# Two statements exchanged in ScalarE's loop over the eight groups of a state-space mixer

## The edit

In ScalarE's program the two statements at the end of the loop's body change places: the split of the group's result and its squares (`columns_of`) now stand ahead of the conversion of the next output tile (`take`). VectorE's program is not touched; there `columns_of(g)` already stands ahead of `take`.

```diff
@@ -1435,8 +1435,8 @@
                 if g < 7:
                     decays(g + 1)
                     x_rows(g + 1)
+                columns_of(g)
                 take("yout", g, hold=1)
-                columns_of(g)
             ple_load(0)
             high(2, 0, 0)
             high(2, 0, 1)
```

## What the kernel has to compute

```python
def ssd_mixer(h, w_in, conv_w, conv_b, dt_bias, a_log, d_skip, norm_g, w_out):
    proj = h @ w_in
    z, xbc, dt_raw = jnp.split(proj, [SSD_D_INNER, SSD_D_INNER + SSD_CONV_DIM], axis=-1)
    xbc = jax.nn.silu(centred_depthwise_conv(xbc, conv_w, conv_b))
...
    y_fwd = ssd_scan(xs, dt[:, :, 0], a[0], grp(b_f), grp(c_f))
    y_bwd = flip(ssd_scan(flip(xs), flip(dt[:, :, 1]), a[1], flip(grp(b_b)), flip(grp(c_b))))
    y = (y_fwd + y_bwd + xs * d_skip[:, None]).reshape(bsz, seqlen, SSD_D_INNER)
    y = rmsnorm(y * jax.nn.silu(z), norm_g)
    return y @ w_out

def first_block(...):
    h = x
    for i in range(DEPTH):
        h = h + 0.5 * swiglu(rmsnorm(h, ffn1_norm[i]), ffn1_w_gu[i], ffn1_w_down[i])
        hn = rmsnorm(h, mix_norm[i])
        if i % N_MIXERS == 0:
            h = h + ssd_mixer(hn, ...)
        else:
            h = h + neighbourhood_attention(hn, ...)
        h = h + 0.5 * swiglu(rmsnorm(h, ffn2_norm[i]), ffn2_w_gu[i], ffn2_w_down[i])
...
```

## Where the time went without the edit

| what | value |
|---|---|
| time, median of 3 (lowest to highest) | 1778.45 us (1777.93 to 1781.33) |
| the profiled execution: time, span | 1778.45 us, 1776.7 us |
| busy: TensorE, VectorE, ScalarE, GpSimd | 97%, 61%, 50%, 7% of the span |
| chain that ended last, by engine | TensorE 92%, VectorE 5%, ScalarE 1%, issue 1% |

### Profiler output for the unedited kernel

How to read it: one execution, slowest core, us unless ns; L and a number is a source line. 1 busy time by engine, 2 the same in 40 slices (tenths; PEclk the granted TensorE clock), 3 DMA queues, 4 the chain that set the end, 5 groups by cost and what they waited for, 6 DMA issues and landing times.

```text
span 1776.7 us, 23181 instructions
## 1 busy us (share of the span) xinstructions
PE 1726.2 (97%) x9432; PEld 1462.7 (82%) x9432; DVE 1080.1 (61%) x1432; ACT 887.2 (50%) x1227; POOL 117.6 (7%) x85
## 2 busy tenths in 40 slices
PE   6999899997899999999999999999999999999998
PEld 5888799996778888888888678888889888888886
DVE  4554577979976554755446766555655455566643
ACT  4443456656555444644445656444553544555432
POOL 0000000000000000000002510000000334200000
PEclk9999999998999999999999999999999999999999
DMA  8665476765436656496554326555565432456552
GB/s 258 190 189 178 136 206 180 201 193 144 135 104 211 190 178 199 148 257 207 179 177 172 124 72 190 182 185 189 183 194 152 136 96 96 131 166 206 173 189 71
DMA packets 244073, 300.58 MB, mean 169 GB/s; under 512 B 9344, under 2 KB 175616, under 8 KB 243968
## 3 DMA queue, kind: packets, MB, share of 16 engines
q1 hardware_dynamic: 238608, 289.78, 51.7%
q10 hardware_dynamic: 5360, 9.32, 2.1%
HBM read 297.96 MB, written 1.11 MB: 168 GB/s over the span
## 4 chain that ended last, share of the span: by engine, by line
PE 92%; DVE 5%; ACT 1%; issue 1%; DMA 0%; POOL 0%; SPq 0%; DVEq 0%; ACTq 0%
PE bank L506 88%; PE bank L509 4%; DVE EW L1848 1%; DVE EW L1640 1%; DVE wlo L1640 1%; DMA h<-in_x 0%; DVE yhl L1643 0%; ACT whi L1179 0%; DVE xTs L1643 0%; DVE xTs L1640 0%; ACT hThi L1179 0%; ACT EW L1176 0%; ACT yhl L1179 0%; ACT xn L1176 0%; DVE bc L1643 0%
## 5 line engine op out<-in xcount | busy, mean ns | idle before, releaser
L1640 DVE TENSOR_TENSOR wlo<-raw,whi 128x2048 fp32r<-128x2048 f32 (+2 forms) x272 | 593.1, 2186 | 333.2 <-ACT whi L1179 333.2
L1179 ACT ACTIVATE whi<-raw 128x2048 fp32r<-128x2048 f32 (+2 forms) x284 | 518.0, 1831 | 264.1 <-PE bank L506 258.3
L506 PE MATMUL bank<-whi,hThi 128*128 128x512 f32 x1072 | 426.8, 398 | 3.3 <-DVE wlo L1640 2.5
L506 PE MATMUL bank<-wlo,hThi 128*128 128x512 f32 x1072 | 418.9, 391 | 0.0
L506 PE MATMUL bank<-whi,hTlo 128*128 128x512 f32 x1072 | 404.4, 392 | 0.0
L506 PE MATMUL bank<-hThi,whi 128*128 128x256 f32 (+1 forms) x912 | 261.6, 287 | 1.4 <-ACT hThi L1179 0.8
L506 PE MATMUL bank<-hTlo,whi 128*128 128x256 f32 (+1 forms) x912 | 258.5, 283 | 0.0
L506 PE MATMUL bank<-hThi,wlo 128*128 128x256 f32 (+1 forms) x912 | 258.3, 283 | 0.0
L506 PEld LDWEIGHTS bank<-whi,hThi 128*128 128x128 f32 x1072 | 202.4, 189 | 46.6 <-issue 3.6
L506 PEld LDWEIGHTS bank<-whi,hTlo 128*128 128x128 f32 x1072 | 202.1, 189 | 44.2 <-DVE hTlo L1643 1.3
L506 PEld LDWEIGHTS bank<-wlo,hThi 128*128 128x128 f32 x1072 | 202.5, 189 | 40.4 <-DVE wlo L1640 0.4
(11 more groups left out here) (200 smaller groups left out, 1974.3 us busy)
## 6 DMA issues: line engine op xcount, KB each, us to landing
raw<-in_ffn_w_gu SPq DMA_DIRECT2D x172, 512.0 KB, 4.9
raw<-in_ffn_w_down SPq DMA_DIRECT2D x40, 1024.0 KB, 5.1
raw<-in_w_in SPq DMA_DIRECT2D x30, 1024.0 KB, 5.2
raw<-in_ssd_w_in SPq DMA_DIRECT2D x16, 1024.0 KB, 5.6
raw<-in_ssd_w_in SPq DMA_DIRECT2D x32, 512.0 KB, 5.4
raw<-in_w_up SPq DMA_DIRECT2D x16, 1024.0 KB, 5.4
raw<-in_w_down SPq DMA_DIRECT2D x16, 1024.0 KB, 5.0
raw<-in_na_w_qkv SPq DMA_DIRECT2D x12, 1024.0 KB, 5.1
```

The source lines that it names most:

```text
L506: return T.e.matmul(out, lhsT, rhs, start=start, stop=stop, skip_group_check=skip)
L1179: return e.activation(out, in_, ACT.Identity, **kw)
L1640: return e.tensor_tensor(out, a, b, op)
```

## Expected

VectorE was taken to set the loop's pace up to group 5, TensorE after that. Five waits of 1.9 us (9.5 us) plus 0.3 us for signals gave 1788.2 us, range 1784.5 to 1791.5 us.

## Measured

New time over old: 1.0055, so slower.

The changed kernel takes 1789.59 us (median; 1788.02 to 1790.8) against 1779.37 us (1777.93 to 1781.33) for the kernel before, over four runs of each: a ratio of 1.0055, with a 95% interval of 1.0042 to 1.0067. By this ratio it is slower by 9.8 us, and by 7.5 to 11.9 us over the interval; the medians lie 10.2 us apart. The profiled spans are 1788.0 and 1776.7 us.

The account below looks back on a forecast made before the run.

Parts of the forecast that it names:

- ScalarE's conversion in front delayed nothing, so taking it away starts nothing sooner: ScalarE, loop: `whi` fills 2.71 us of waiting for VectorE's gated result, so `columns_of` ahead of it cannot start `yhl` sooner.
- VectorE would wait about 1.9 us for the late conversion: VectorE, before `wlo`: the 1.90 us `whi`, now behind splits and square, is ready at about 450.9 us, delaying VectorE's queue.
- The 0.3 us that the prediction added for the signal between the engines: Loop, groups 1 to 5: 0.3 us for the signal from engine to engine, added to the 9.5 us of waits.
- Five groups pay and the last two do not: Loop: `wlo` stands on the chain in groups 1 to 5, costing 9.5 us; TensorE paces groups 6 and 7, costing nothing.
- ScalarE's exponentials of the next group wait for VectorE anyway: ScalarE, loop: the next group's exponentials wait for VectorE in any case; no separate size was given.
- TensorE's longer gaps could lower its clock and add a few microseconds where it takes over: TensorE, where it takes over: longer gaps could lower its granted clock, adding a few microseconds; the range's upper end.
- The other outcome that it named, that ScalarE's earlier readiness would make the wait good: Loop: earlier split or exponentials keep the period at 13.55 us, the time at 1778.5 us; chance of no change 0.04.

## Afterwards

### Why the prediction was right

The cause of the loss, outright: in five of the eight groups VectorE, which sets the pace there, waits 1.84 us for ScalarE's conversion of the next weight tile (`whi`), from which VectorE's own conversion (`wlo`) is made, and the time from one group to the next goes from 13.55 to 15.48 us. Five times 1.93 us is 9.65 us; the chain that ended last shows 9.64 us in the loop, and the times a loss of 9.8 us (7.5 to 11.9 us). With the changed order kept on ScalarE and VectorE's own conversion moved 4.1 us later in its program, the wait was gone in these five groups and the kernel took 1778.34 us, ratio 0.9998 (0.9989 to 1.0007) to the kernel before.

- *ScalarE's conversion in front delayed nothing, so taking it away starts nothing sooner.* Right. ScalarE waited 2.71 us for VectorE's gated result before the change and 4.51 us after it, and VectorE's wait for ScalarE's half of the split stayed at 0.39 us.
- *VectorE would wait about 1.9 us for the late conversion.* Right: `wlo` comes 1.93 us later in each of the five groups, 1.84 us of wait and 0.09 us by which the waiting `wlo` lies longer on the chain (2.29 against 2.20 us), since it no longer overlaps the instruction ahead of it. The 0.3 us that the prediction added for the signal between the engines rested on no row: from the end of `whi` to the start of `wlo` the chain shows 0.02 to 0.03 us, so 0.1 to 0.15 us in five groups. With the conversion placed ahead of the square instead of behind it, the wait was 1.32 us and the loop lost 7.02 us: the loss follows the wait.
- *Five groups pay and the last two do not.* Right. With the exchange in the last two groups alone, VectorE waited 1.84 and 0.98 us there, and the kernel took 1778.48 us, ratio 0.9998 (0.9988 to 1.0007). The longer wait came out of the 3.49 us for which VectorE had waited for TensorE before; 1.56 us of that were left.
- *ScalarE's exponentials of the next group wait for VectorE anyway.* Right in what it was needed for, not to the letter. The first four do not wait for VectorE: they follow straight behind ScalarE's own work, 1.34 us after the start of the split before the change and 3.14 us after it. The next one does wait for VectorE, 2.09 us before and 2.22 us after. The late start cost nothing: in these five groups VectorE waited for no exponential, and with `wlo` moved they began just as late, 3.15 us, in a kernel that lost nothing.
- *TensorE's longer gaps could lower its clock and add a few microseconds where it takes over.* Its condition came true and its cost did not. In the loop of the changed kernel the granted clock does fall in some groups (last section), but TensorE has time to spare there; in the stretch that it sets itself, from 510.38 us, the clock is 1.00 and the length 22.71 us, against 22.73 us before. The prediction gave no reason why the cost should stay away, so this is luck in part: the gap in front of that stretch was one of the shorter, 1.89 us, while behind each of the two gaps of 3.46 us the clock fell to 0.50. A group at the lower clock ended some 1.6 us later, an estimate from the gaps behind (3.46 - 1.85 us); what the last stretch would lose at that clock was not measured. With the conversion ahead of the square the gap there was 2.92 us, and the stretch was 22.73 us long all the same.
- *The other outcome that it named, that ScalarE's earlier readiness would make the wait good,* did not come about: ScalarE had nothing that it could deliver sooner.

The size, 9.8 us predicted, is that of the loop (9.64 us) to 0.2 us. The measured 1789.59 us lie 1.4 us above the predicted 1788.2 us; of this, 0.9 us is the median of the kernel before, which was 1779.37 us when the two were measured together, and the rest is less than the runs' scatter.

The Trainium skill, "Perfetto Trace Analysis", section "Optimization Strategy", says to look, within the regime of interest, for the gaps on the engine that one wants to speed up, and for the instruction that ends them. The trace agrees: over the whole span of the changed kernel VectorE is busy for 60% only, but in the loop its new gap of 1.84 us, ended by `whi`, is the loss. The Trainium skill, "ScalarE: Activation LUTs", section "What ACT_TABLE_LOAD costs", gives 186 ns and 0.833 ns per element for an ACTIVATE with immediate scale and bias, and so an estimate of 1.89 us for 2048 elements. The trace agrees, with 1.90 us for `whi`.

### What to carry to other kernels

On an engine that works in order, a statement placed where the engine would only wait is free as long as it fits into that wait, and moving it behind the thing waited for delays it by all that stands between; so ask first whether the statement in front delays anything, and then who needs its result next. Such a delay is worth its full size in the groups in which the waiting engine sets the pace, and nothing in those in which it soon waits for another engine; count the groups on the chain. The cure can lie on the other engine as well: moving the consumer behind 4.1 us of work that it had to do anyway made the late producer free.

### What the runs showed of the hardware

Two things of TensorE's granted clock. In the loop of the changed kernel TensorE's gaps alternate from group 2 on: 1.86, 3.46, 1.85, 3.46 and 1.89 us. Its timeline, first line of groups 3 and 4:

```profile
463.96 1.03 PE L506 MATMUL bank<-gate,cst 128*2 128x128 f32 x8 [3.46 <-DVE EW L1640]
...
479.43 1.03 PE L506 MATMUL bank<-gate,cst 128*2 128x128 f32 x8 [1.85 <-DVE EW L1640]
```

The stretches of 2 us behind the longer gap and behind the shorter one (stretch, us, busy us of PE, PEld, DVE, ACT and POOL with instructions, granted clock, DMA share, GB/s):

```profile
466.00:468.00 2.00, 2.00 (x7) 1.52 (x6) 1.58 (x5) 0.84 (x3) 0.00 (x0) 0.50 0.07 25
...
482.00:484.00 2.00, 2.00 (x11) 1.65 (x10) 1.61 (x4) 1.37 (x4) 0.00 (x0) 1.00 0.02 4
```

After the idle 3.46 us the clock fell to 0.50, the 1.2 GHz level; after 1.85 us it stayed at 1.00, 2.4 GHz. The length of the gap alone does not decide it: in the kernel with the conversion between the split and the square two groups, at 462.63 and at 477.58 us, begin behind the same gap of 2.92 us, and the granted clock is 1.00 from 464 to 466 us in the one and 0.53 from 480 to 482 us in the other. In group 1 of the changed kernel it fell as well, to 0.56, behind a gap of 2.10 us. From there on the slower group ended later and so had the shorter gap behind it, which would explain the alternation; this was read, not tried. The loop's period is 15.48 us in both kinds of group, so the lower clock cost nothing.

The other is the 2.09 us by which the chain of the changed kernel is late before VectorE's first decay weights on it (`EW`). Some 1.5 us of them lie in one TensorE stretch of 768 matmuls, although its instructions are the same. The chain in the kernel before and then in the changed kernel:

```profile
215.54 92.51 PE bank L506 x768
```

```profile
216.14 93.99 PE bank L506 x768
```

The 4 us at its start, in the kernel before and then in the changed kernel (columns as above):

```profile
216.00:220.00 4.00, 4.00 (x37) 4.00 (x36) 1.81 (x6) 3.97 (x6) 0.00 (x0) 1.00 0.00 0
```

```profile
216.00:220.00 4.00, 3.86 (x21) 3.89 (x22) 2.24 (x6) 3.97 (x6) 0.00 (x0) 0.59 0.00 0
```

TensorE had been nearly idle from 208 to 212 us in both (busy 0.77 and 0.16 us), and the clock came back before 216 us in the one execution and later in the other. Both lengths turn up among the other kernels, whose code is the same there: 92.52 us with VectorE's conversion moved, 94.10 us with the exchange in groups 6 and 7 alone, which was as fast as the kernel before, and 94.03 us with the conversion between the split and the square. So these 1.5 us more likely belong to the execution than to the change; with one profile of each kernel this is not shown. The Trainium skill, "TensorE: Matmul & The Clock Gate", "Part 1: The HAM clock gate (the "warmup" mystery)", says that an idle TensorE drops to 1.2 GHz and that the point at which it comes back differs from run to run; the profiles agree, with granted clocks of 0.59 and 1.00 in the same 4 us.
